# Two blocks of the recurrent projection move into the last pair of attention heads

### What does this kernel compute?

```python
mod = (jax.nn.silu(c) @ lw['w_mod'] + lw['b_mod']).reshape(B, N_MOD, 1, D_MODEL)
shift1, scale1, gate1, shift2, scale2, gate2 = (mod[:, i] for i in range(N_MOD))
h = rms_norm(x, lw['norm1_g']) * (1.0 + scale1) + shift1
p = h @ lw['w_in']
p_rwkv = p[..., :RWKV_PROJ]
...
# rwkv_mix
prev = jnp.concatenate([p_prev[:, None, :].astype(p.dtype), p[:, :-1]], axis=1)
ps = p + mu * (prev - p)                      # r, k, v and the low-rank rows wd, ad, gd
w = -jax.nn.softplus(-(w0 + jnp.tanh(wd) @ w_up).astype(f32)) - 0.5
a = jax.nn.sigmoid((a0 + ad @ a_up).astype(f32))
g = jax.nn.sigmoid(gd) @ g_up
...
# sb_block, for each head
z = jnp.einsum('bqhd,bkhd->bhqk', q, k) * (HEAD_DIM ** -0.5) + bias
log_not = jnp.where(mask, jax.nn.log_sigmoid(-z), 0.0)
...
A = jnp.where(mask, jnp.exp(jax.nn.log_sigmoid(z) + tail), 0.0)
y = jnp.einsum('bhqk,bkhd->bqhd', A, v)
```

### What does the change do?

Blocks `LORA` and 4, now the first two of the order, are projected in `attention`, between the units of its last pair, and kept in the first two rows of `mT`; `rwkv_project` copies them from there and projects the other five. The projection has two PSUM banks instead of three, and the modulation has one of its own, starts after the first piece and no longer waits for the low-rank products. The steps between pieces are reassigned. The first half of the values is loaded with the others, into five slots instead of six.

```diff
-PROJECT_ORDER = (LORA, 2, 0, 3, 1, 4, 5)
+PROJECT_ORDER, EARLY = (LORA, 4, 2, 0, 3, 1, 5), 2
...
# rwkv_project
-    PIECES, SLOTS = ((0, 384), (384, 768), (768, TOK)), 3
+    PIECES, SLOTS = ((0, 384), (384, 768), (768, TOK)), 2
-    mods_at = {(n, c): 1 for n in range(2, RF) for c in range(3)}
-    for at in ((2, 0), (2, 1), (6, 1), (6, 2)):
+    mods_at = {(n, c): 1 for n in range(EARLY, RF) for c in range(3)}
+    for at in ((6, 1), (6, 2)):
         mods_at.pop(at)
-    for at in ((3, 2), (4, 2), (5, 2), (5, 0), (4, 1)):
+    for at in ((3, 2), (4, 2), (5, 2)):
         mods_at[at] = 2
...
-        ps_mod, ps_c = ps_x[:, 3, :], ps_l[:, 0:RF * SB].rearrange("p (f b) -> p f b", f=RF)
+        ps_mod, ps_c = ph.ps("ps_mod", [P, 512]), ps_l[:, 0:RF * SB].rearrange("p (f b) -> p f b", f=RF)
...
                 def modulate(i):
                     wide, k = i // KT, i % KT
                     if i == 0:
-                        pe.wait_ge(s["w_sig"], 6)
-                        pe.wait_ge(s["a_sig"], 6)
                         pe.wait_ge(s["const"], CONSTS)
...
-                between = {(0, 1): turn_carried,
-                           (1, 1): lambda: ups((0, 0), (0, 1)),
-                           (1, 2): lambda: ups((0, 2), (1, 0)),
-                           (2, 0): lambda: ups((1, 1), (1, 2)),
-                           (2, 1): lambda: head_sums(0),
...
-                           (5, 1): lambda: bonus_sums(0),
-                           (6, 1): lambda: bonus_sums(1)}
-                for n in range(RF):
+                between = {(2, 0): turn_carried,
+                           (2, 1): lambda: ups((0, 0), (0, 1)),
+                           (2, 2): lambda: ups((0, 2), (1, 0)),
+                           (3, 0): lambda: ups((1, 1), (1, 2)),
+                           (3, 1): lambda: head_sums(0),
...
+                           (6, 0): lambda: bonus_sums(0),
+                           (6, 2): lambda: bonus_sums(1)}
+                for n in range(EARLY, RF):
                     for c in range(3):
                         project(n, c)
...
                 def keep_p(n, c):
                     i, (lo, hi) = 3 * n + c, PIECES[c]
-                    act.wait_ge(s["projected"], i + 1)
+                    if n >= EARLY:
+                        act.wait_ge(s["projected"], i - 3 * EARLY + 1)
...
-                    nc.scalar.activation(p_at[:, n % 2, 1 + lo:1 + hi], ps[:, i % SLOTS, 0:hi - lo], ACT.Copy).then_inc(s["p_kept"], 1)
+                    p = ps[:, i % SLOTS, 0:hi - lo] if n >= EARLY else mT[:, n, lo:hi]
+                    nc.scalar.activation(p_at[:, n % 2, 1 + lo:1 + hi], p, ACT.Copy).then_inc(s["p_kept"], 1)
...
# attention
-                    at = OQ + x_ * SBW + j * P
+                    at = OQ + x_ * SBW + j * P if j < PAIRS else PROJECT_ORDER[x_] * P
                     sp.dma_start(w[:, x_, :, :], w_view[:, :, at:at + P]).then_inc(w_loaded[x_], 16)
...
-                load_half(sp, T["cache_v"], keep["v_first"], keep["table"], 0, 0, keep["v_first_loaded"])
                 for j in range(PAIRS):
                     store(j)
-                    if j + 2 < PAIRS:
+                    if j + 2 <= PAIRS:
                         load(j + 2, 0)
                         load(j + 2, 1)
...
                 def fill(n, part):
                     j, i = pair_of(n) + 1, n % NT
-                    if n >= UNITS or j == PAIRS:
+                    if n >= UNITS:
                         return
...
+                def keep_early(x_, c):
+                    act.wait_ge(g["proj_done"], 6 * PAIRS + 3 * x_ + c + 1)
+                    nc.scalar.activation(mT[:, x_, slice(*THIRDS[c])], third(PAIRS, x_, c), ACT.Copy).then_inc(g["qk_kept"], 1)
...
-                        keep_third(pair_of(n) + 1, i // 3, i % 3)
+                        if pair_of(n) + 1 < PAIRS:
+                            keep_third(pair_of(n) + 1, i // 3, i % 3)
+                        else:
+                            keep_early(i // 3, i % 3)
...
# sampled_attention
-        V_SLOTS = 6
-        v = [keep["v_first"]] + [ph.sb(f"v{x_}", [P, HALF_PAGES, SBW]) for x_ in range(1, V_SLOTS)]
+        V_SLOTS = 5
+        v = [ph.sb(f"v{x_}", [P, HALF_PAGES, SBW]) for x_ in range(V_SLOTS)]
...
                 for b in range(SB):
                     for half in range(2):
-                        if b or half:
-                            load_values(b, half)
+                        load_values(b, half)
```

More of the change, by code:

```diff
@@ L558, in _ @@
                                 load_mod_step(i + 2)
-                        if (n, c) == (4, 2):
+                        if (n, c) == (5, 2):
                             store_lasts(0, range(0, FIRST_LASTS))
@@ L562, in _ @@
                             store_mod(0)
-                    if n + 2 < RF:
-                        sp.wait_ge(s["projected"], 3 * (n + 1))
+                    if EARLY <= n < RF - 2:
+                        sp.wait_ge(s["projected"], 3 * (n + 1 - EARLY))
                         load(n + 2)
@@ L578, in project @@
                     if c == 0:
-                        pe.wait_ge(w_loaded[n % 2], n // 2 * 16 + 16)
-                    if i >= SLOTS:
+                        pe.wait_ge(w_loaded[n % 2], n // 2 * 16)
+                    if i >= 3 * EARLY + SLOTS:
                         pe.wait_ge(s["p_kept"], i - SLOTS + 1)
@@ L662, in modulate @@
                     last.then_inc(s["mod_step"], 1)
-                between = {(0, 1): turn_carried,
-                           (1, 1): lambda: ups((0, 0), (0, 1)),
-                           (1, 2): lambda: ups((0, 2), (1, 0)),
-                           (2, 0): lambda: ups((1, 1), (1, 2)),
-                           (2, 1): lambda: head_sums(0),
[L669 to L672, removed]
-                           (5, 1): lambda: bonus_sums(0),
-                           (6, 1): lambda: bonus_sums(1)}
-                for n in range(RF):
+                between = {(2, 0): turn_carried,
[3 more added lines that the diff above has]
+                           (3, 1): lambda: head_sums(0),
+                           (4, 0): lambda: gate_ups(0),
+                           (4, 1): lambda: gate_ups(1),
+                           (5, 0): lambda: head_sums(1),
+                           (5, 1): lambda: turn_lasts(range(0, FIRST_LASTS)),
+                           (6, 0): lambda: bonus_sums(0),
+                           (6, 2): lambda: bonus_sums(1)}
+                for n in range(EARLY, RF):
                     for c in range(3):
@@ L748, in _ @@
                 act.wait_ge(s["zeroed"], 1)
[L749 to L757, removed]
+                before = {(1, 0): lora, (2, 2): lambda: (sigmoids(0, 0), sigmoids(0, 1)),
+                          (3, 0): lambda: (square(0), sigmoids(0, 2), sigmoids(1, 0)),
+                          (3, 1): lambda: (sigmoids(1, 1), sigmoids(1, 2), exps(0)),
+                          (3, 2): lambda: (exps(1), roots(0)),
+                          (4, 1): lambda: keep_gates(0),
+                          (4, 2): lambda: keep_gates(1),
+                          (5, 0): lambda: square(1),
+                          (5, 1): lambda: roots(1),
+                          (5, 2): lambda: keep_rows(0, 0, FIRST_LASTS)}
                 for n in range(RF):
@@ L855, in _ @@
                 dve.wait_ge(s["const"], CONSTS)
[L856 to L863, removed]
+                before = {(2, 2): lambda: (logs(0, 0), logs(0, 1)),
+                          (3, 0): lambda: (logs(0, 2), logs(1, 0)),
+                          (3, 1): lambda: (logs(1, 1), logs(1, 2)),
+                          (4, 0): lambda: keys(0),
+                          (4, 1): lambda: products(0),
+                          (5, 2): lambda: keys(1),
+                          (6, 1): lambda: products(1),
+                          (6, 2): lambda: [bonus(0, c) for c in range(3)]}
                 for n in range(RF):
@@ L1702, in project @@
                         if j and i:
-                            pe.wait_ge(g["qk_kept"], 8 * j + KEPT_BY[i - 1])
+                            pe.wait_ge(g["qk_kept"], 8 * j + (KEPT_BY[i - 1] if j < PAIRS else i))
                         elif i >= 4:
@@ L1847, in _ @@
                         keep_keys(pair_of(n), n % NT - 1)
-                    if n < UNITS and pair_of(n) + 1 < PAIRS and n % NT in (0, 1, 2, 3, 5, 7):
+                    if n < UNITS and n % NT in (0, 1, 2, 3, 5, 7):
                         i = n % NT if n % NT < 4 else (n % NT + 3) // 2
-                        keep_third(pair_of(n) + 1, i // 3, i % 3)
+                        if pair_of(n) + 1 < PAIRS:
+                            keep_third(pair_of(n) + 1, i // 3, i % 3)
+                        else:
+                            keep_early(i // 3, i % 3)
             @block.vector
@@ L1946, in _ @@
                         load_keys(b, half)
-                for n in range(2):
+                for n in range(EARLY, EARLY + 2):
```

(5 more changed lines are left out.)

### Where does the old version spend its time?

How to read it: one execution, slowest core, us unless ns; L and a number is a source line. 1 busy time by engine, 2 the same in 40 slices (tenths; PEclk the granted TensorE clock), 3 DMA queues, 4 the chain that set the end, 5 groups by cost and what they waited for, 6 DMA issues and landing times. The chain is left out here.

```text
span 1443.4 us, 29072 instructions
## 1 busy us (share of the span) xinstructions
PE 1245.0 (86%) x10925; PEld 769.6 (53%) x10925; DVE 594.9 (41%) x1007; ACT 412.9 (29%) x850; POOL 174.6 (12%) x380
## 2 busy tenths in 40 slices
PE   5899989999976888999889987799926999999955
PEld 2465466565644565554569887344414555555421
DVE  3300514464555554466235556223371222222227
ACT  3100205565665563431112322012110111111113
POOL 0100101112121442000000000400001110011040
PEclk9899989999998899999989999799957999999978
DMA  9300305101000894247321000710107679856875
GB/s 359 115 0 0 112 15 161 41 5 46 17 1 17 309 404 129 71 138 258 91 104 18 4 4 3 219 70 30 44 8 287 208 251 349 294 164 231 296 264 179
DMA packets 88554, 191.78 MB, mean 133 GB/s; under 512 B 18523, under 2 KB 41570, under 8 KB 83203
## 3 DMA queue, kind: packets, MB, share of 16 engines
q1 hardware_dynamic: 70244, 142.36, 28.7%
q0 software_dynamic: 11056, 36.45, 7.2%
q10 hardware_dynamic: 7152, 11.55, 2.5%
HBM read 163.01 MB, written 27.31 MB: 132 GB/s over the span
## 5 line engine op out<-in xcount | busy, mean ns | idle before, releaser
L2660 PE MATMUL ex_ps_g<-all_mT,ex_xt 128*64 128x256 f32 x1344 | 156.2, 385 | 4.6 <-DMA all_mT<-in_exp_wu 3.2
L2270 PE MATMUL op_ps_o<-all_hT,op_m_t 128*128 128x512 f32 x256 | 115.7, 608 | 7.8 <-POOL op_m_t L2250 7.8
L2660 PEld LDWEIGHTS ex_ps_g<-all_mT,ex_xt 128*64 128x64 f32 x1344 | 93.7, 138 | 53.7 <-DMA all_mT<-in_exp_wu 4.8
L583 PE MATMUL rp_ps<-all_hT,kv_rp_w 128*128 128x384 f32 (+1 forms) x336 | 107.0, 473 | 0.8 <-PEq L1932 0.8
L352 PE MATMUL fr_big<-all_mT,all_hT 128*128 128x256 f32 (+3 forms) x288 | 95.7, 496 | 3.0 <-DVE all_hT L405 3.0
L1707 PE MATMUL at_ps_p<-all_hT,mix_at_w 128*128 128x363 f32 (+1 forms) x288 | 96.0, 476 | 0.0
L1862 DVE TENSOR_TENSOR_SCAN mix_v_g<-mix_v_g 128x1024 f32<-128x1024 f32 (+3 forms) x32 | 46.8, 1485 | 102.1 <-ACT at_A L1814 72.8
L583 PEld LDWEIGHTS rp_ps<-all_hT,kv_rp_w 128*128 128x128 f32 x336 | 62.5, 190 | 46.5 <-issue 10.9
L2679 PE MATMUL ex_ps_y<-all_hT,ex_hid_T 128*64 128x512 f32 x336 | 80.4, 599 | 4.3 <-DMA all_hT<-in_exp_wd 1.9
L2270 PEld LDWEIGHTS op_ps_o<-all_hT,op_m_t 128*128 128x128 f32 x256 | 48.5, 194 | 66.1 <-issue 57.9
L352 PEld LDWEIGHTS fr_big<-all_mT,all_hT 128*128 128x128 f32 (+1 forms) x288 | 54.6, 190 | 43.5 <-issue 38.2
(11 more groups left out here) (470 smaller groups left out, 2066.7 us busy)
## 6 DMA issues: line engine op xcount, KB each, us to landing
all_mT<-in_exp_wg SPq DMA_DIRECT2D x34, 512.0 KB, 5.8
all_mT<-in_exp_wu SPq DMA_DIRECT2D x34, 512.0 KB, 7.6
all_hT<-in_exp_wd SPq DMA_DIRECT2D x17, 1024.0 KB, 8.0
rp_w_mod<-in_w_mod SPq DMA_DIRECT2D x16, 1024.0 KB, 5.1
sa_v<-in_cache_v POOLq DMA_DIRECT2D x52, 256.0 KB, 5.6
slot_rows<-ex_y ACTq DMA_DIRECT2D x84, 128.0 KB, 5.9
rwkv_R<-in_cache_k SPq DMA_DIRECT2D x32, 256.0 KB, 5.7
rwkv_B<-in_cache_k SPq DMA_DIRECT2D x32, 256.0 KB, 6.1
```

Of the source, the lines that this page charges most:

```text
L583: last = nc.tensor.matmul(ps[:, i % SLOTS, 0:hi - lo], w[:, n % 2, k, :], hT[:, k, lo:hi], start=(k == 0), stop=(k == KT - 1))
L2270: last = nc.tensor.matmul(ps_o[0:m, u, lo:lo + 512], m_t[:, u, k, 0:m], w[:, k, lo:lo + 512], start=(k == 0), stop=(k == KT - 1))
L2660: final = nc.tensor.matmul(ps_g[rows, u, 0:DE], xt[:, k, HALVES[u]], w1[:, u, x_, k, :], start=(k == 0), stop=(k == KT - 1))
```

### How long did it take before?

| what | before |
|---|---|
| median of 3 runs | 1441.96 us (1438.92 to 1447.1) |
| profiled execution, its own time | 1445.0 us |
| span of its trace | 1443.4 us |
| granted TensorE clock, mean (1 is full) | 0.941 |
| TensorE matmuls busy | 1245.0 us, 86% |
| VectorE busy | 594.9 us, 41% |
| ScalarE busy | 412.9 us, 29% |
| GpSimd busy | 174.6 us, 12% |
| mean DMA rate | 133 GB/s |

### Did it help?

Faster: a run takes 1.6% less time than it did.

The changed kernel takes 1423.4 us (median of 4 runs, 1417.7 to 1429.2) against 1444.0 us before (4 runs, 1438.9 to 1447.1). The estimated ratio is 0.984, with a 95% interval of 0.981 to 0.987; that of the two medians is 0.986.

What follows compares the result with a forecast made beforehand. The prediction took the recurrent projection to be bound by TensorE. Its terms, -30 + 1 + 8 + 1 + 1 = -19 us, gave 1423 us from 1442, with a range of 1413 to 1435 us.

Steps and rivals of the forecast that it cites:

- The projection's matmuls leave the path: Recurrent projection: bound by TensorE, so the first six pieces' 30.0 us of matmuls, once moved out, come off the kernel's time.
- The last pair takes no longer: Last pair of attention heads: takes in the moved matmuls without growing, with only 1 us added for six more ScalarE copies.
- the prediction's way to a slower kernel: Last pair takes the 30 us on top of its 60; projection's start stalls 15 us more: 1457 us; slower by over 0.5%: 0.03.
- Stalls at the projection's start, 8 us: Projection's start: TensorE soon needs carried rows, modulation constants, first weights and low-rank rows, with two banks, not three: 8 us.
- 1 us at its end for the later bonus sums: End of the recurrent projection: the bonus sums come later and add 1 us.
- The carried rows and the low-rank products, also feared: Projection's start: TensorE needs carried rows after one piece, unmixed low-rank rows after the second; part of the 8 us of stalls.
- The first value pages loaded later and one slot less: First value pages no longer loaded early and one slot less: about 1 us in a stage whose DMA share is 0.82.

### Why was the prediction right, and which of its terms were not?

**The main cause.** The gain is the move: 30.0 us of matmuls (two blocks, six pieces) left the recurrent projection, where TensorE was busy 140.3 of 145.9 us, and went into the last pair of attention heads (32.1 us as they are cut there), where it was busy only 37.1 of 55.7 us. The projection became 26.0 us shorter and the last pair 7.9 us longer; with the sampled attention's 0.7 us that is 18.8 us, of the 20.6 us between the medians. With the modulation back in its old bank and three banks for the projection, but the blocks moved, the kernel took 1423.0 us; with the new banks and the five value slots, but all seven blocks in the projection, 1444.0 us. Both ran beside the kernel before at 1446.8 us. The forecast of 1423 us rested on this mechanism, and it held.

The Trainium skill says, in "Perfetto Trace Analysis", section "Optimization Strategy", that where the most-contended engine changes over time, interleaving those regimes may help. The traces agree here: a stage bound by TensorE and one with a third of TensorE idle became 18.1 us shorter together (26.0 less 7.9).

**The projection's matmuls leave the path: right.** VectorE and ScalarE, busy 74.6 and 37.5 us in it, did not become the limit when it shrank to 119.9 us.

**The last pair takes no longer: this step failed.** It was priced at 1 us, for six more ScalarE copies, and measured 7.9 us. The argument was that the pair before it, with such matmuls, took 57 us, and the last one 60 us without. Both were the lengths of windows that the reader of the trace had chosen. From its first score matmul to that of the next pair the third pair took 62.3 us, and the last, to the end of its values, 55.7 us. The last pair was a chain through ScalarE, VectorE and TensorE with holes; with the added matmuls it becomes what the other pairs are, TensorE busy 60.5 of 63.6 us. That this is TensorE and not the copies was shown by leaving out three quarters of the added matmuls, with all copies kept: the pair took 54.0 us and the kernel 1416.2 us.

Nor did the pair take the whole 30 us on top, as the prediction's way to a slower kernel had it. Of the 32.1 us of added matmuls 15.4 us went into time in which TensorE had idled (18.6 us before, 3.2 us after). And the pair's own matmuls, the same number of records, became 6.0 us shorter, 32.8 us in place of 38.8 us, at a granted clock of 1.00 in place of 0.90. (Sums by tile count overlapping records twice, so these numbers don't add up to the 7.9 us exactly.) The prediction had no term for the clock.

**Stalls at the projection's start, 8 us, and 1 us at its end for the later bonus sums: right in kind, too large.** Of the 30.0 us that left, the stage gave back 4.0 us in all (30.0 less 26.0). TensorE waited 0.90 us for the modulation's bias row and 2.49 us for its first weights. The modulation step and the piece behind these waits ran 0.88 and 1.35 us longer than the same work later, at a lower clock (the last section), and the last bonus sums waited 0.58 us. Against this, three waits of before were shorter or gone: 0.82 us for modulation weights, 0.87 us for ScalarE before the last transposes, and 0.88 of the 3.83 us before the next stage's first matmul. That gives 3.6 of the 4.0 us. The carried rows and the low-rank products, also feared, didn't wait: while TensorE waited for the weights, VectorE and ScalarE got the low-rank rows ready. Starting the modulation later doesn't save the 4 us either: with it put after the low-rank products the stage took 119.9 us again, with 1.87 us of waiting for ScalarE in the place of the first loads. That kernel had three banks for the projection, so two in place of three cost nothing that shows; with all seven blocks in the stage two gave 145.6 us, against 145.9 us.

**The first value pages loaded later and one slot less, 1 us: not seen.** The sampled attention took 101.0 us before and 100.3 us after. With the same five slots it took 100.5 to 102.4 us in the three other kernels, so a cost of a microsecond can't be told from scatter here.

The errors were +6.9 us for the last pair, -5.0 us for the projection's two ends and -1.7 us for the value pages. That they nearly cancel is luck, and so the time came out closer than its terms.

### What carries over to other kernels?

A stage that is a chain between engines can take in matmuls from a stage that TensorE bounds, but not for nothing: count the chain stage's idle TensorE time (here 18.6 of 55.7 us) against what is put in (32.1 us), and expect the stage to end up with TensorE as its limit. That count alone gives 13.5 us here, where 7.9 us were measured, since the stage's own matmuls also became 6.0 us shorter at a higher granted clock. The price is better read off a sibling stage that already carries the same work, between marks of the program (first matmul to first matmul) and not from windows of round lengths: the third pair, 62.3 us, would have given 6.6 us. And when work is taken away from the head of a stage, look at which loads it had been covering.

### What did the runs show of the hardware?

Filling the gaps of the last pair went with a higher granted clock: 0.90 and 0.88 in the two kernels that add no matmuls there, 0.94 in the one that adds a quarter of them, 1.00 in the two that add all. The work that was there already got faster. The pair's own matmuls by the PSUM tile that they write, scores (`at_ps_z`), transposes (`at_ps_a`) and values (`at_ps_o`), before and then after (windows of one tile each: stretch, length, busy us of PE, PEld and the engine that reads the tile, clock, DMA share, GB/s):

```profile
411.96:467.63 55.67, 11.78 (x48) 4.39 (x48) 23.49 (x48) 0.90 0.04 11
411.96:467.63 55.67, 13.82 (x83) 9.13 (x83) 12.90 (x29) 0.90 0.04 11
411.96:467.63 55.67, 13.16 (x150) 9.56 (x148) 1.36 (x2) 0.90 0.04 11
```

```profile
406.83:470.44 63.61, 9.91 (x48) 3.79 (x48) 23.52 (x48) 1.00 0.06 17
406.83:470.44 63.61, 12.08 (x83) 9.74 (x83) 12.60 (x29) 1.00 0.06 17
406.83:470.44 63.61, 10.79 (x150) 7.83 (x148) 1.36 (x2) 1.00 0.06 17
```

They sum to 38.8 us before and 32.8 us after. With three quarters of the added matmuls left out the pair was even shorter than with none: 53.97 us against 55.67 us, though TensorE had 24 more matmul records to run in it (305 against 281). The same 16 matmuls of one unit's values, in the kernel before and then with a quarter of the added matmuls (TensorE's timeline):

```profile
442.84 1.93 PE L1757 MATMUL at_ps_o<-rwkv_R,mix_v_sb 128*64 128x128 f32 x16
```

```profile
440.57 1.09 PE L1758 MATMUL at_ps_o<-rwkv_R,mix_v_sb 128*64 128x128 f32 x16
```

Before, TensorE had idled 2.29 us just ahead of this stretch, and with a quarter of the added matmuls 1.02 us; the granted clock was 0.65 from 442 to 445 us in the one, and 1.00 from 439.75 to 443 us in the other. At the projection's start of the changed kernel the clock fell likewise (windows):

```profile
570.00:576.00 6.00, 5.26 (x16) 2.96 (x16) 1.11 (x7) 1.30 (x3) 3.87 (x15) 1.00 0.25 16
576.00:582.00 6.00, 2.62 (x24) 0.89 (x23) 3.91 (x8) 0.99 (x3) 4.52 (x14) 0.74 0.84 308
582.00:590.00 8.00, 8.00 (x26) 3.92 (x20) 4.48 (x9) 3.66 (x8) 0.00 (x0) 0.77 0.50 174
590.00:600.00 10.00, 10.00 (x51) 5.01 (x48) 5.25 (x9) 4.36 (x9) 0.00 (x0) 1.00 0.31 107
```

TensorE was busy 2.62 of 6 us, and the granted clock of this stretch and the next was 0.74 and 0.77, part of the time at 1.2 GHz instead of 2.4; after busy microseconds it was back at 1.00. The Trainium skill's "TensorE: Matmul & The Clock Gate", Part 1 ("The HAM clock gate"), says that the throttled clock is the default and that activity releases it; these rows agree. How much of the 1.7 us between the two shorter pairs is the clock and how much the shift of waits was not measured apart, and each pair's time is from one execution (a second kernel with no added matmuls, all seven blocks in the projection, had a last pair of 55.88 us).
